# State-space stage: each engine's work listed unit by unit in place of eight slots

## The edit

The eight slots are gone. Each engine has one list a unit, in which the work of the unit, the tiles of the next unit, the closing work of the one before, and the sample steps (by unit number modulo 4, `b`) are single entries. Steps that were one function are parted: on TensorE the y product `py` and the state product `pst`; on VectorE the reading of the y product, the state update and the y sum; the logarithm and the exponential of the norm on ScalarE. The order of the shared banks follows the new list (`PP_ORDER`). The taps (`Dg`) of the next group are written tile by tile. No instruction's size changes, and no buffer is added.

```diff
-    PP_SLOTS = ([("p", 2)], [("p", 3)], [("p", 0)], [("p", 1)], [("c", 2), ("c", 3)], [("z", 0)], [("c", 0), ("c", 1)], [("z", 1)])
+    PP_ORDER = (("p", 2, -1), ("p", 3, -1), ("pyt", 0, 1), ("p", 0, -1), ("p", 1, -1),
+                ("c", 2, -1), ("c", 3, -1), ("z", 0, -1), ("c", 0, -1), ("c", 1, -1),
+                ("z", 1, -1), ("pms", 0, 1))
...
-            def back(u, c):
+            def py(u, c):
                 n = 4 * u + c
-                e.wait_ge(*dve_done["MT", n])
                 if n:
                     e.wait_ge(*dve_done["ytok", n - 1])
+                e.wait_ge(*dve_done["MT", n])
...
+            def pst(u, c):
+                n = 4 * u + c
+                e.wait_ge(*pool_done["xdtd", u])
                 if n:
                     e.wait_ge(*dve_done["H", n - 1])
-                e.wait_ge(*pool_done["xdtd", u])
```

TensorE's list, for the part that every unit has (b = 0 to 3 have sample steps between):

```diff
+            for n in range(-1, 34):
...
+                    seg(n, 0)
+                    item("p", n + 1, 2)
+                    seg(n, 1)
+                    item("p", n + 1, 3)
+                    epi(n - 1, 0)
+                    seg(n, 2)
+                    py(n, 0)
+                    seg(n, 3)
+                    pst(n, 0)
+                    item("p", n + 1, 0)
+                    item("p", n + 1, 1)
+                    pst(n, 1)
+                    item("c", n + 1, 2)
+                    py(n, 1)
+                    item("c", n + 1, 3)
+                    btok(n + 1)
+                    item("z", n + 1, 0)
+                    item("c", n + 1, 0)
+                    cb(n + 1)
+                    pst(n, 2)
+                    py(n, 2)
+                    item("c", n + 1, 1)
+                    item("z", n + 1, 1)
+                    pst(n, 3)
+                    py(n, 3)
+                    xtok(n + 1)
+                    epi(n - 1, 1)
```

ScalarE's (`decay` is the exponential of `seg`, `state` the copy of the state that `py` reads, `swap` a table change ahead of its use):

```diff
+                    item("p", n + 1, 2)
+                    decay(n, 1)
+                    state(n, 0)
+                    epi(n - 2, 2)
+                    item("p", n + 1, 3)
+                    decay(n, 2)
+                    decay(n, 3)
+                    swap(n, 0)
+                    item("p", n + 1, 0)
+                    state(n, 1)
+                    item("p", n + 1, 1)
+                    item("c", n + 1, 2)
+                    item("c", n + 1, 3)
+                    btok(n + 1)
+                    state(n, 2)
+                    item("z", n + 1, 0)
+                    item("c", n + 1, 0)
+                    epi(n - 1, 0)
+                    state(n, 3)
+                    item("c", n + 1, 1)
+                    item("z", n + 1, 1)
+                    swap(n, 1)
+                    epi(n - 1, 1)
+                    decay(n + 1, 0)
```

VectorE's and GpSimd's:

```diff
+                    mt(n, 0)
+                    mt(n, 1)
+                    skip(n - 1)
+                    state(n, 0)
+                    ytmp_(n, 0)
+                    mt(n, 2)
+                    ytok_(n, 0)
+                    state(n, 1)
+                    ytmp_(n, 1)
+                    mt(n, 3)
+                    ytok_(n, 1)
+                    ynorm(n - 2)
+                    ytmp_(n, 2)
+                    state(n, 2)
+                    ytok_(n, 2)
+                    scores(n + 1)
+                    ytmp_(n, 3)
+                    stepped(n + 1)
+                    ytok_(n, 3)
+                    state(n, 3)
...
+                    halo(n + 1)
+                    halves(n)
+                    decayed(n, 0)
+                    decayed(n, 1)
+                    gated(n - 1)
+                    decayed(n, 2)
+                    decayed(n, 3)
```

More of the change, by code:

```diff
@@ L362, in pp_table @@
         out = []
[L364 to L376, removed]
-        return out
-    PP_SLOTS = ([("p", 2)], [("p", 3)], [("p", 0)], [("p", 1)], [("c", 2), ("c", 3)], [("z", 0)], [("c", 0), ("c", 1)], [("z", 1)])
+        for n in range(-1, 35):
+            for k, j, lag in PP_ORDER:
+                if 0 <= n - lag < 32:
+                    out.append(((k, n - lag, j), dve_done if k == "pyt" else act_done))
+        return out
+    PP_ORDER = (("p", 2, -1), ("p", 3, -1), ("pyt", 0, 1), ("p", 0, -1), ("p", 1, -1),
+                ("c", 2, -1), ("c", 3, -1), ("z", 0, -1), ("c", 0, -1), ("c", 1, -1),
+                ("z", 1, -1), ("pms", 0, 1))
     pp = pp_table()
@@ L797, in merge @@
                     ins.then_inc(*pe_done.up("mg", m))
[L799 to L824, removed]
+            for n in range(-1, 34):
+                b, g = n % 4, n // 4
+                if n == 32:
+                    merge(2, 0)
+                if b == 1 and n < 30:
+                    step(g, "x", 0)
+                if 0 <= n < 32:
+                    seg(n, 0)
+                if n < 31:
+                    item("p", n + 1, 2)
+                if 0 <= n < 32:
+                    seg(n, 1)
+                if b == 0 and n < 29:
+                    step(g, "f", 0)
+                if b == 1 and n < 30:
+                    step(g, "b1", 0)
+                if n < 31:
+                    item("p", n + 1, 3)
+                if b == 2:
+                    step(g, "Y", 2)
+                if 1 <= n < 33:
+                    epi(n - 1, 0)
+                if n == 32:
+                    merge(2, 1)
+                    merge(3, 0)
+                    merge(3, 1)
+                if 0 <= n < 32:
+                    seg(n, 2)
+                if b == 1 and n < 30:
+                    step(g, "b2", 0)
+                if 0 <= n < 32:
+                    py(n, 0)
+                if b == 3 and n >= 3:
+                    step(g, "ms", 0)
+                if 0 <= n < 32:
+                    seg(n, 3)
+                    pst(n, 0)
+                if b == 2:
+                    step(g, "S", 2)
+                if n < 31:
+                    item("p", n + 1, 0)
+                if b == 3 and n >= 3:
+                    step(g, "S", 4)
+                if b == 1 and n < 30:
+                    step(g, "y1", 0)
+                if n < 31:
+                    item("p", n + 1, 1)
+                if 0 <= n < 32:
+                    pst(n, 1)
+                if n == 31:
+                    merge(0, 0)
+                    merge(0, 1)
+                if b == 1 and n < 30:
+                    step(g, "Y", 0)
+                if n < 31:
+                    item("c", n + 1, 2)
+                if b == 2:
+                    step(g, "Y", 3)
+                if 0 <= n < 32:
+                    py(n, 1)
+                if b == 3 and n >= 3:
+                    step(g, "S", 5)
+                if n < 31:
+                    item("c", n + 1, 3)
+                if b == 1 and n < 30:
+                    step(g, "S", 0)
+                if n < 31:
+                    btok(n + 1)
+                    item("z", n + 1, 0)
+                    item("c", n + 1, 0)
+                    cb(n + 1)
+                if 0 <= n < 32:
+                    pst(n, 2)
+                if n == 31:
+                    merge(1, 0)
+                if 0 <= n < 32:
+                    py(n, 2)
+                if b == 2:
+                    step(g, "S", 3)
+                if b == 1 and n < 30:
+                    step(g, "Y", 1)
+                if n < 31:
+                    item("c", n + 1, 1)
+                if b == 0 and n < 29:
+                    step(g, "c", 0)
+                if b == 3 and n >= 3:
+                    step(g, "S", 6)
+                if n < 31:
+                    item("z", n + 1, 1)
+                if b == 1 and n < 30:
+                    step(g, "S", 1)
+                if 0 <= n < 32:
+                    pst(n, 3)
+                if b == 2:
+                    step(g, "yt", 0)
+                if 0 <= n < 32:
+                    py(n, 3)
+                if n < 31:
+                    xtok(n + 1)
+                if b == 3 and n >= 3:
+                    step(g, "S", 7)
+                if 1 <= n < 33:
+                    epi(n - 1, 1)
+                if n == 31:
+                    merge(1, 1)
@@ L1076, in swap @@
                 e.activation(out=wrm[:, j:j + 1], in_=epsb, func=AF.Exp if j else AF.Silu).then_inc(*act_done.up("wrm", n, j))
[L1078 to L1113, removed]
@@ L1114, in _, with btok @@
-            sgate(3)
-            epi(31, 1)
+            def btok(u):
+                e.wait_ge(*pe_done["ptb", u])
+                e.activation(out=Btok[u % 2], in_=v3(psb(4)[:, 0:512], 4), func=AF.Copy).then_inc(*act_done.up("Btok", u))
+            for n in range(-1, 34):
+                b, g = n % 4, n // 4
+                if n == 32:
+                    sgate(1)
+                    sgate(2)
+                if n < 31:
+                    item("p", n + 1, 2)
+                if 0 <= n < 32:
+                    decay(n, 1)
+                    state(n, 0)
+                if n >= 2:
+                    epi(n - 2, 2)
+                if n < 31:
+                    item("p", n + 1, 3)
```

(225 more changed lines are left out.)

185 lines of the change are left out of this document (51 added, 134 removed), and 3 rows, old and new, of the table STEP_AT.

## The program it belongs to

```python
def layer(...):
    h = rmsnorm(x, g_pre) * (1.0 + scale[:, None]) + shift[:, None]
    proj = h @ w_in                                   # z, xbc, dt and the other branch
    ...
    xbc, new_ssm_buf = causal_dwconv(xbc, ssm_buf, ssm_dw_w, ssm_dw_b)   # 4 taps
    xs, bm, cm = split_cols(silu(xbc), ...)
    y, new_h = ssd_scan(xs, dt, a, bm, cm, ssm_h, 128)
    y = (y + ssm_d[:, None] * xs).reshape(bsz, L, SSM_DIM) * jax.nn.silu(z)
    y = rmsnorm(y.reshape(bsz, L, 8, 256), 1.0).reshape(bsz, L, SSM_DIM) * ssm_norm_g
    branch_ssm = y @ w_ssm_out
    ...

def ssd_scan(...):                                    # chunks of 128 tokens
    decay = exp(where(mask, cum_q - cum_k, -inf))
    y_intra = ((cc @ bc.T) * decay) @ xdt
    st = bc.T @ (xdt * decay_end)
    h_next = chunk_decay * h_prev + st                # over the 16 chunks in order
    y_inter = (cc @ h_prev) * exp(cum)
```

## Baseline

| | before |
|---|---|
| time, median of 2 runs | 1510.4 us (1504.17 and 1516.63) |
| the profiled execution, its own time | 1488.57 us |
| its span on the slowest core | 1487.0 us |
| spans of the 8 cores | 1473.2 to 1487.0 us |
| TensorE busy | 1324.5 us, 89% |
| VectorE / ScalarE / GpSimd busy | 777.8 / 743.9 / 570.4 us |
| state-space stage, first to last projection matmul | 401.3 to 1111.4 us |

### One profiled run, no edit

One profiled execution on the slowest core, in us unless ns is written; L12 is line 12 of the kernel. 1 busy time (PEld: TensorE's weight loads), 2 busy tenths in 40 slices (PEclk: granted clock), 3 DMA queues, 4 the chain that ended last, 5 costly groups with the idle time before them and its releaser, 6 DMA issues.

```text
span 1487.0 us, 29179 instructions; the slowest of 8 cores (1473.2 to 1487.0 us)
## 1 busy us (share of the span) xinstructions
PE 1324.5 (89%) x8604; PEld 673.8 (45%) x8604; DVE 777.8 (52%) x1519; ACT 743.9 (50%) x1468; POOL 570.4 (38%) x613
## 2 busy tenths in 40 slices
PE   5769888884979999998999989999998999999997
PEld 2424444544534444444544544454444444544443
DVE  1533676966226757577585766758576122111123
ACT  1223643564656767667767766767674111111143
POOL 1111332400136656466555546556453001222255
PEclk9979999996899999999999999999999999999999
DMA  9975546303122614336152452613333824232156
GB/s 286 225 141 112 98 76 160 67 17 79 78 50 46 143 47 116 94 75 145 41 133 62 97 127 54 160 30 87 94 79 92 259 39 99 44 67 54 22 175 236
DMA packets 125520, 152.65 MB, mean 103 GB/s; under 512 B 29374, under 2 KB 105406, under 8 KB 121242
## 3 DMA queue, kind: packets, MB, share of 16 engines
q1 hardware_dynamic: 112410, 104.70, 23.1%
q0 software_dynamic: 12960, 46.08, 18.8%
HBM read 155.76 MB, written 43.95 MB: 134 GB/s over the span
## 4 chain that ended last, share of the span: by engine, by line
PE 65%; DMA 7%; issue 7%; DVE 7%; ACT 6%; POOL 6%; SPq 1%; DVEq 0%; ACTq 0%; POOLq 0%
PE ps L653 16%; PE ps L793 11%; PE ps L796 7%; PE ps L504 6%; PE ps L851 4%; PE ps L649 4%; PE ps L572 3%; DMA wa<-w_ada 2%; DMA ud<-ust 2%; POOL Dg L1646 1%; PE ps L453 1%; POOL h0f L1684 1%; DVE bst L1239 1%; DVE ynst L1410 1%; PE ps L685 1%
## 5 line engine op out<-in xcount | busy, mean ns | idle before, releaser
L653 PE MATMUL ps<-hT,rb 128*128 128x512 bf16 x1536 | 364.3, 380 | 38.2 <-ACT xact L989 18.6
L653 PEld LDWEIGHTS ps<-hT,rb 128*128 128x128 bf16 x1536 | 142.7, 98 | 222.4 <-issue 75.6
L1071 ACT ACTIVATE sgc<-ps 128x512 f32<-128x512 f32 (+1 forms) x80 | 40.8, 522 | 234.1 <-PE ps L796 231.0
L504 PE MATMUL ps<-wv,hT 128*128 128x512 bf16 (+1 forms) x544 | 128.8, 398 | 16.5 <-DVE ust L1210 15.0
L649 PE MATMUL ps<-xpad,Dg 128*128 128x512 bf16 x512 | 123.8, 382 | 7.9 <-POOL xpad L1654 6.6
L1774 POOL TENSOR_TENSOR xdtd<-xdt,dt_all 128x1024 bf16<-128x1024 bf16 x32 | 60.8, 1901 | 169.1 <-DVE xdt L1512 162.2
L1665 POOL TENSOR_TENSOR Hd<-HT,dt_all 128x256 f32<-128x256 f32 x128 | 85.3, 666 | 97.3 <-DVE HT L1385 96.9
L1381 DVE TENSOR_TENSOR ytmp<-ps,dt_all 128x256 f32<-128x256 f32 x128 | 54.0, 422 | 126.7 <-PE ps L702 126.3
L793 PE MATMUL ps<-yn,rc 128*128 128x512 bf16 x512 | 115.7, 379 | 0.0
L1373 DVE SCALAR_TENSOR_TENSOR MT<-ps,cbm 128x512 bf16<-128x512 f32 x128 | 87.5, 685 | 51.9 <-ACT ps L999 43.4
L984 ACT ACTIVATE xpad<-ps 128x512 bf16<-128x512 f32 x128 | 76.3, 596 | 60.1 <-PE ps L653 55.8
(11 more groups left out here) (268 smaller groups left out, 2583.7 us busy)
## 6 DMA issues: line engine op xcount, KB each, us to landing
h0f<-st_h SPq DMA_DIRECT2D x64, 256.0 KB, 4.3
o_hs<-h0f SPq DMA_DIRECT2D x64, 256.0 KB, 2.9
wa<-w_ada SPq DMA_DIRECT2D x12, 1024.0 KB, 15.6
rb<-w_wg POOLq DMA_DIRECT2D x8, 1536.0 KB, 11.4
xt<-xp SPq DMA_DIRECT2D x16, 512.0 KB, 14.3
h0T<-st_hT POOLq DMA_DIRECT2D x32, 256.0 KB, 4.9
ynd<-ynst SPq DMA_DIRECT2D x32, 256.0 KB, 2.2
yn<-ynd SPq DMA_DIRECT2D x4, 2048.0 KB, 21.5
```

Source lines behind the costliest of these rows:

```text
L504: ins = e.matmul(ps[2 * (n % 2) + j][0:np_, :], lhsT=hT[:, kc, a:a + np_], rhs=w[:, j, kc, :], start=(kc == 0), stop=(kc == 7))
L653: ins = e.matmul(bank, lhsT=w[:, kc, c0_:c0_ + 128], rhs=hT[:, kc, blk(s)], start=(kc == 0), stop=(kc == 7))
```

## Forecast, written ahead of the run

TensorE, in program order, was taken to bound the state-space stage; 34 us of waits removed in the window, 41 us over the stage, less about 6 us of new waits, gives 35 us off 1510.4: 1475 us, range 1457 to 1502.

## Timing with the edit

Change in run time: -5.1%.

The changed kernel took 1445.0 us (median of 13 runs) against 1503.3 us for the kernel before (10 runs). The ratio is 0.9486, with a 95% interval of 0.942 to 0.9552: 5.1% faster, some 77 us (the interval is 67 to 87 us). The ratio leaves out executions in which the cores of one die ran at a lower clock; the medians do not. The profiled execution took 1426.12 us.

A forecast was written before the change was run, and what follows sets the result against it.

The forecast's parts named there:

- a z tile for the conv activation: State-space stage, TensorE: projection or z tile waits for activation of the conv tile whose bank it needs; 17.2 us, nearly all removed.
- a p tile for the logarithm: State-space stage, TensorE: p tile in slot 1 waits for the logarithm of the norm; 10.9 us, expected to go nearly whole.
- a p tile for the skip product: State-space stage, TensorE: another p tile waits for VectorE's skip product; 6.0 us, expected to go nearly whole.
- the 0.4 us per chunk: In-order GpSimd and VectorE queues delay the recurrent state in 128 chunks: 51 us, time 1526 us; slower by over 2%: 0.05.
- shown idle time, 62.9 us: TensorE's idle time over the state-space stage, taken as the most a new order can gain; 4% of the time.
- 34 us of the 46.8 us idle: TensorE from 500 to 1100 us: three named waits expected to go nearly whole, 41 us over the stage.
- the waits behind GpSimd: TensorE's waits behind GpSimd in the state-space stage, 3.2 us, expected to stay.
- 6 us back as new waits: State-space stage: about 6 us expected to return as new short waits where sample steps share a unit.
- a y product and the B transposes stand between the conv tiles and it: TensorE's new order: chunk 1's y product and B transposes between conv tile 2 and z tile meet the 17.2 us wait.

## Review

### Why the prediction was right on the direction and wrong on the size

Here "the stage" is the state-space stage, from its first to its last projection matmul, as a median over the 8 cores: 709.9 us before, 636.4 us after.

**What was right.** The prediction said that TensorE bounds the stage, that no matmul is added or removed, and that the gain is time in which TensorE waited. That held. The three waits that were named (a z tile for the conv activation, a p tile for the logarithm, a p tile for the skip product) are gone, and the 0.4 us per chunk (51 us in all) that the queues of GpSimd and VectorE might have cost did not come. The kernel became 5.1% faster, by some 77 us, where 35 us were forecast (1475 us, range 1457 to 1502); the median is 1445.0 us.

**First step that failed: the waits were counted at the length that the profile shows.** The prediction took TensorE's shown idle time, 62.9 us from 401 to 1121 us, as the most that an order can be worth, and summed the gain from shown waits alone; a gain in busy time was put at nothing. The stage alone became 73.5 us shorter. On core 3 it went from 710.0 to 636.0 us: shown idle time fell by 48.1 us (58.1 to 9.9), and busy time by 25.9 us (651.94 to 626.08) with 4556 and 4554 matmuls, the same work, at a mean clock of 0.99 in both. Of the 74 us, 35 are the forecast, 13 are shown idle time beyond it, and 26 are busy time, of which about 22 are tails of matmuls and the rest perhaps the clock before 500 us, by estimate. Each wait hides the 0.17 us tail of the matmul before it, and shorter breaks are hidden whole. The wait ahead of the z tile at 706.07 us showed 1.31 us; from the start of the eight matmuls before it (702.86) to its own start there are 3.21 us, and eight take 1.73, so it cost 1.48:

```profile
702.86 1.90 PE L649 MATMUL ps<-xpad,Dg 128*128 128x512 bf16 x8
```

Measured so over 500 to 1000 us, the kernel before lost 63.0 us, not the 40.2 us shown, which is 63.0 x 710/500 = 89 us over the stage, by estimate; that is the ceiling the prediction needed. The Trainium skill, in Perfetto Trace Analysis, Identifying the Most-Contended Engine, calls matmul busy time no good measure of how close a kernel is to its limit, since matmuls are pipelined, and points to the weight loads, among others. The trace agrees: weight loads were 336.16 of 710 us (47%) before and 342.17 of 636 us (54%) after, 14% more by share, where the same work in 636 in place of 710 us is 12% more and the busy share rose only from 92 to 98%.

**Second step that failed: what stays and what returns.** The prediction let 34 us of the 46.8 us idle from 500 to 1100 us go, kept the waits behind GpSimd, and gave 6 us back as new waits. From 500 to 1000 us the trace after shows 2.2 us of listed waits in all on core 3, where the trace before showed 38.7. The waits behind GpSimd (4.8 us of these) are gone, and what is new is 2.0 us of one sample step. Why they went is seen only in part: each queue's list was new, and GpSimd's was not tested alone.

**A reason that held only in part.** The prediction said that the z tile no longer waits because a y product and the B transposes stand between the conv tiles and it. Their place matters, but not as a filler: with the z tile put directly behind the two conv tiles, and the y product and the transposes behind it, the stage took 684 us against 636, and TensorE waited only 1.1 us in 500 for the activation; ScalarE waited 40.6 us in 500 for the B transposes that its list has ahead of the z eviction. The table load of 1.28 us on ScalarE that stood ahead of the conv evictions, and so held up the old eviction, was not named in the prediction at all. Moved in the kernel before, with one seg and one decay that make room for it, it took 10.2 us off the stage, and the wait for the activation fell from 14.5 to 1.9 us in 500; put back in the changed kernel it cost 23.9 us.

**The main cause of the gain.** The lists of the engines now agree with one another about which bank is filled and emptied next, and when, so TensorE almost never waits: 2.2 us of listed waits in 500, from 38.7. It is shown from both sides. With TensorE's new list alone the stage took 823 us, with TensorE's old list alone in the changed kernel 779 us, against 710 with all old and 636 with all new (in both mixed kernels some entries had to stand where the other queues allow, so neither holds a list pure). Mended one by one in the old order, the two largest causes on ScalarE, the late table load and the late logarithm, gave 16.0 us of 73.5; VectorE's entries then headed the waits. Undoing the parting of the state product and state update from the y product on both engines cost the changed kernel 15.4 us. These costs do not add up to the whole in a unique way. How much each further entry carries wasn't separated and stays open: GpSimd's list above all, the taps written tile by tile, and the order of the waits within a product.

### What to carry to other kernels

Before costing a reordering of a TensorE-bound stage, take its idle time as a lower bound: add a matmul's tail (here 0.17 us) for each break, or compare start-to-start times with those of an undisturbed row. Engines with in-order queues that hand buffers to one another have to be ordered as one list; a new order on TensorE alone cost 113 us here, where the orders of all together brought 73.5. Put a table change where its engine would wait anyway, and mend the largest wait first knowing that part of it may come back at the next engine, here about half of what was shown.

### What the runs showed of the hardware

A table load took 1.28 us and nothing more: the activation before it ended at 720.65, the load began at 720.67 and the next activation at 721.96. The Trainium skill, in ScalarE: Activation LUTs, What ACT_TABLE_LOAD costs, gives about 1283 ns for the load, which agrees, and about 1380 ns of drain beside it, which these rows do not show; the whole switch took 1.31 us here.

In the changed kernel the granted clock differed between the cores of one execution up to 480 us. Busy time by stretch, (PE, PEld, DVE, ACT, POOL, then clock, DMA share, GB/s), first core 0, then core 3:

```profile
300.00:400.00 100.00, 79.36 (x370) 47.02 (x374) 48.36 (x117) 59.06 (x150) 0.53 (x1) 0.70 0.21 58
400.00:500.00 100.00, 93.19 (x556) 49.89 (x566) 43.46 (x87) 56.81 (x113) 48.32 (x63) 0.82 0.22 47
450.00:460.00 10.00, 9.91 (x72) 5.49 (x72) 6.19 (x14) 6.48 (x15) 5.31 (x5) 0.81 0.01 2
```

```profile
300.00:400.00 100.00, 81.10 (x420) 47.85 (x420) 49.96 (x119) 63.40 (x161) 5.98 (x8) 0.81 0.20 59
400.00:500.00 100.00, 92.99 (x681) 50.13 (x680) 58.14 (x111) 68.74 (x133) 56.72 (x72) 0.97 0.29 71
450.00:460.00 10.00, 10.00 (x67) 5.40 (x66) 5.90 (x13) 7.96 (x16) 5.80 (x8) 1.00 0.26 42
```

Core 3 moved between the two levels, 1.2 and 2.4 GHz. Core 0 did not only that: from 430 to 470 us each stretch of 10 us has 0.81, the same value four times and neither of the two levels, and the matmuls there are slower by as much. Eight of 512 columns take 2.10 us from start to start (454.77 to 456.87), against 1.73:

```profile
454.77 2.27 PE L638 MATMUL ps<-hT,rb 128*128 128x512 bf16 x8
456.87 0.44 PE L670 MATMUL ps<-RH,LH 128*128 128x512 bf16 x1
```

From 300 to 400 us TensorE had been busy 79 and 81 of 100 us, yet core 0 was granted 0.70 and 0.82 where core 3 got 0.81 and 0.97; core 0 began the stage 13 us later (405.4 against 392.3 us) and took 8 us longer in it (644.2 against 636.0). From 500 us on both had the full clock. What set the two apart isn't shown.
